# A fused two-block kernel: another order of rounding and remainders in the up half of its MLP

**Profile.** The page is one execution under the profiler, slowest core; times in us unless marked ns, Lnnn a source line. Parts: engine busy times, 40 slices in busy tenths (PEclk is TensorE's granted clock), DMA queues, the critical chain, the costliest instruction groups (busy, mean ns, idle before and its releaser), DMA issues.

```text
span 3457.3 us, 57768 instructions
## 1 busy us (share of the span) xinstructions
PE 3283.2 (95%) x23026; PEld 2687.1 (78%) x23026; DVE 2166.8 (63%) x3283; ACT 1183.7 (34%) x1550; POOL 188.6 (5%) x298
## 2 busy tenths in 40 slices
PE   6899989989998899998999999998999999999998
PEld 3674676457777799987888888886888788888887
DVE  2185654663333565667777777787656767667767
ACT  1212021022222321234434343444544543444344
POOL 0000000111222100000000000000000000000000
PEclk9999999999999999999999999999999999999999
DMA  9864624722112477754676767673444556656654
GB/s 364 327 230 170 264 105 158 292 92 84 71 44 84 190 309 307 292 185 158 246 263 235 272 229 282 231 268 122 158 153 176 172 193 234 235 187 229 233 177 151
DMA packets 99280, 706.33 MB, mean 204 GB/s; under 512 B 11008, under 2 KB 11008, under 8 KB 17920
## 3 DMA queue, kind: packets, MB, share of 16 engines
q1 hardware_dynamic: 74880, 523.27, 41.5%
q0 software_dynamic: 23184, 169.88, 13.3%
q10 hardware_dynamic: 1008, 10.23, 0.7%
HBM read 697.05 MB, written 6.29 MB: 203 GB/s over the span
## 4 chain that ended last, share of the span: by engine, by line
PE 76%; DVE 9%; issue 6%; ACT 4%; DMA 3%; DVEq 0%; ACTq 0%; SPq 0%; POOLq 0%
PE ps L2352 25%; PE ps L2351 13%; PE ps L535 10%; PE ps L966 6%; PE ps L2086 3%; ACT rows_parts L2310 3%; PE ps L355 2%; PE ps L1542 2%; PE ps L2348 2%; PE ps L2068 2%; PE ps L2067 2%; PE ps L2069 2%; PE ps L1556 1%; DVE work L2196 1%; DMA ring<-in_conv_u 1%
## 5 line engine op out<-in xcount | busy, mean ns | idle before, releaser
L2352 PE MATMUL ps<-hT_parts,rows_parts 128*128 128x512 f32 x3210 | 1129.8, 394 | 0.0
L2351 PE MATMUL ps<-hT_parts,ring_parts 128*128 128x256 f32 x3210 | 900.7, 281 | 2.0 <-DVE hT_parts L2324 2.0
L2315 DVE TENSOR_TENSOR ring_parts<-ring,rows_parts 128x2048 fp32r<-128x2048 f32 (+1 forms) x340 | 769.6, 2264 | 208.6 <-ACT rows_parts L2310 207.2
L2310 ACT ACTIVATE rows_parts<-ring 128x2048 fp32r<-128x2048 f32 (+1 forms) x340 | 643.8, 1895 | 414.9 <-DMA ring<-in_mlp_u 167.6
L2352 PEld LDWEIGHTS ps<-hT_parts,rows_parts 128*128 128x128 f32 x3210 | 603.5, 188 | 125.6
L2351 PEld LDWEIGHTS ps<-hT_parts,ring_parts 128*128 128x128 f32 x3210 | 608.0, 189 | 12.9 <-DVE hT_parts L2324 3.2
L2352 PE MATMUL ps<-work_parts,rows_parts 128*128 128x512 f32 x1616 | 573.3, 396 | 0.0
L2351 PE MATMUL ps<-work_parts,ring_parts 128*128 128x256 f32 x1616 | 453.1, 280 | 4.6 <-DVE work_parts L2540 4.6
L535 PE MATMUL ps<-hT,ring 128*128 128x512 f32 (+1 forms) x1088 | 374.2, 505 | 7.4 <-ACT work L1294 4.3
L2352 PEld LDWEIGHTS ps<-work_parts,rows_parts 128*128 128x128 f32 x1616 | 303.6, 188 | 68.2
L535 PEld LDWEIGHTS ps<-hT,ring 128*128 128x128 f32 x1088 | 206.0, 190 | 173.8 <-issue 162.1
(11 more groups left out here) (444 smaller groups left out, 3784.3 us busy)
## 6 DMA issues: line engine op xcount, KB each, us to landing
ring<-in_mlp_u SPq DMA_DIRECT2D x128, 1024.0 KB, 4.9
ring<-in_ffn_u SPq DMA_DIRECT2D x88, 1024.0 KB, 4.8
rows<-in_mod_r POOLq DMA_DIRECT2D x64, 1024.0 KB, 5.2
ring<-in_gate_u SPq DMA_DIRECT2D x64, 1024.0 KB, 6.7
work<-in_ada_r POOLq DMA_DIRECT2D x64, 1024.0 KB, 5.1
ring<-in_in_u SPq DMA_DIRECT2D x36, 1024.0 KB, 4.8
ring<-in_mod_u SPq DMA_DIRECT2D x32, 1024.0 KB, 7.7
rows<-in_ada_r POOLq DMA_DIRECT2D x32, 1024.0 KB, 7.6
```

The source lines that it names most:

```text
L2310: act.activation(unit_high(u)[:, 0:size], slot(u)[:, 0:size], ACT.Copy).then_inc(hi_done, 1)
L2315: dve.tensor_tensor(ring_parts[:, u % SLOTS, 0:size], slot(u)[:, 0:size], unit_high(u)[:, 0:size].bitcast(F32), ALU.subtract)\
L2351: pe.matmul(ps[:, b, low_half], low, top(kt), start=False, stop=False)
L2352: mm = pe.matmul(ps[:, b, :], high, both(kt), start=False, stop=kt == kts - 1)
```

**Timings so far.**

| what | value |
|---|---|
| median of 3 runs | 3455.66 us (3454.62 to 3462.45) |
| the profiled execution | 3459.0 us, span 3457.3 us |
| TensorE (PE) busy | 3283.2 us, 95% of the span |
| VectorE (DVE) busy | 2166.8 us, 63% |
| ScalarE (ACT) busy | 1183.7 us, 34% |
| weight remainder, L2315 | 2264 ns each |
| weight rounding, L2310 | 1895 ns each |
| weight unit of the MLP, issue to landing | 4.9 us |

**Task.**

```python
D_MODEL = 2048
SEQ = 256
D_FF = 4 * D_MODEL

def sq_relu_mlp(h, w_up, w_down):
    return jnp.square(jax.nn.relu(h @ w_up)) @ w_down
```

**Patch.** ScalarE, in the up half: `round_unit` moves ahead of the wait for the square and the activation's rounding, except at n = 15, where it stays behind them. VectorE, in the up half: `rest_unit` moves from the head of the turn to between the square and the wait for the rounded activation; at n = 15 it moves behind the activation's remainder. The down half keeps its order.

```diff
@@ scalar @@
                         if n < KT:
                             act.wait_ge(act_split, q * KT + (n + 1))
                             small_out(act, seg_mlp + n, n % MLP_BANKS, rl[:, n % 2:n % 2 + 1, :], FIRST, up_half, q * (2 * KT))
+                        if n != KT - 1:
+                            round_unit(act, seg_mlp + n + AHEAD_ACT, q * (2 * KT))
+                        if n < KT:
                             act.wait_ge(sqr_done, q * KT + (n + 1))
                             act.activation(act_high[:, n:n + 1, :], rl[:, n % 2:n % 2 + 1, :], ACT.Copy).then_inc(act_hi, 1)
-                        round_unit(act, seg_mlp + n + AHEAD_ACT, q * (2 * KT))
+                        if n == KT - 1:
+                            round_unit(act, seg_mlp + n + AHEAD_ACT, q * (2 * KT))
@@ vector @@
-                        if n:
+                        if n >= KT:
                             rest_unit(dve, seg_mlp + n + AHEAD_DVE, q * (2 * KT))
                         if n < KT:
                             r = rl[:, n % 2:n % 2 + 1, :]
                             large_add(dve, q * KT + (n + 1), b, r, SECOND, up_half)
                             dve.wait_ge(bk.free[b], q * MLP_USES + (use + 1))
                             dve.scalar_tensor_tensor(r, r, 0.0, r, ALU.max, ALU.mult).then_inc(sqr_done, 1)
+                            if 0 < n < KT - 1:
+                                rest_unit(dve, seg_mlp + n + AHEAD_DVE, q * (2 * KT))
                             dve.wait_ge(act_hi, q * KT + (n + 1))
                             dve.tensor_tensor(act_low[:, n:n + 1, :], r, act_high[:, n:n + 1, :].bitcast(F32), ALU.subtract).then_inc(act_split, 1)
+                            if n == KT - 1:
+                                rest_unit(dve, seg_mlp + n + AHEAD_DVE, q * (2 * KT))
```

**Effect.** Change in run time: -0.38%.

With the change the kernel takes 3443.83 us (median of 5 runs, 3441.43 to 3451.62); the kernel before, beside it, 3455.66 us (5 runs, 3454.36 to 3462.45). The ratio of the two sets of runs is 0.9962, 95% interval 0.9946 to 0.9977: 0.4% faster; by the two medians alone it is 0.3%.

The account below looks back on a forecast made before the run. TensorE was taken to bound the squared-ReLU MLP, its idle time being what can be won: 8.2 + 4.6 - 1 = 11.8 us off 3455.7 gives 3443.9 us. Predicted 3444 us, range 3440 to 3451.

Parts of the forecast that it names:

- TensorE's idle time is all there is to win: Squared-ReLU MLP: TensorE bounds the kernel, so only its idle time, 8.2 us and 4.6 us, can be won.
- The ring: Up halves: ScalarE and VectorE wait on each other, 5.38 us a turn, 6.50 with a late column; 16 turns make 90.6 us.
- nothing is ever caught up: Up halves: sixteen turns take 90.6 us, as much as TensorE needs, so VectorE reaches the last activations late.
- VectorE's turn shrinks to its own work, and it then waits for TensorE: Up halves: VectorE's turn falls from 5.38 to 3.5 us, with a column from 6.50 to 6.0; TensorE no longer waits.
- Up halves: An up half of 16 units took 2.1 us more than undisturbed; about 8.2 us in all to be won.
- the start of the first quarter: First quarter's start, where two units end together: may lose about 1 us.
- the mechanism that the prediction named for the other side: Up units: ScalarE's rounding waits for late weight transfers, stalling both engines; 0.3 us more in each of 64 gives 3475 us.
- The last activations of each up half: Last activation has its weight work behind it after the change, so 4.6 us of TensorE's waits should go too.
- The sum: Whole kernel: 8.2 + 4.6 - 1 = 11.8 us of 3455.7 saved, so 3443.9 us.

**Why the prediction was right, and where its reason fell short.**

**The outcome and its main cause.** The change saved 11.8 us by the medians; by the two traces the MLP alone became 12.4 us shorter: 8.1 us in the up halves of quarters 2 to 4, 5.0 us in the four down halves, less 0.8 us in the first up half. The main cause: at the start of quarters 2 to 4 VectorE stood idle for 6.3 to 7.3 us at its loop's jump back and began 5.7 to 5.8 us late, and in the old order ScalarE and VectorE waited for each other in a ring (5.38 us a turn, 6.50 with a late column, mean 5.66) that could not make this up against TensorE's 5.59 us a unit. The new order gives VectorE slack, so that the late start is absorbed. Two runs on the kernel before, in its old order, show that it takes both. With VectorE's loop written out, so without the jump, its MLP stretch fell from 717.1 to 704.2 us; with the late columns' product cut to 16 of 2048 columns, so with a shorter turn, it fell to 704.1 us. The change gave 704.7 us.

**TensorE's idle time is all there is to win: right.** Its busy time stayed (3283.2 and 3284.9 us); its waits in the MLP fell from 19 for weight remainders and 4 for last activations, 11.0 us, to 2 waits of 2.6 us. That is 8.4 of the 12.4 us; a disturbed unit also ran longer than its wait (6.19 us with a wait of 0.42 us, against 5.59 us undisturbed).

**The ring, in which ScalarE's weight rounding waited for VectorE's square and VectorE for the rounded weights, with a turn as long as TensorE's unit: half right.** It was real, and cutting it worked. That "nothing is ever caught up" was right too. But the prediction took it as the reason why VectorE is late, and left out what made it late; with a timely start the same ring kept quarters 2 to 4 at 89.4 us, without a wait. Over the 16 units of an up half the ring falls some 1.2 us behind TensorE (16 times 5.66 against 89.4 us), which alone costs nothing: started in time, VectorE stayed 3.3 to 5.1 us ahead from the fourth unit to the last but one of an up half (quarter 3, loop written out). So the ring was a missing reserve and not by itself the cause. The trace had the missing piece, three idle times of VectorE put down to "issue", 20.4 us in all.

**VectorE's turn shrinks to its own work, and it then waits for TensorE: right.** Forecast were 3.5 us, and 6.0 us with a late column. In the changed kernel add, square, weight remainder and activation's remainder took 3.4 us (2190.74 to 2194.16 us), 6.0 us with a column; VectorE then waited 2.17 us for the copy of a result that TensorE had just finished.

**Both engines' parts of the change: one would do.** ScalarE's part alone (weights rounded ahead of the activation) took the stretch to 703.1 us and the kernel to 3444.65 us beside 3460.45. VectorE's part alone took it to 708.0 us: after each jump ScalarE still rounded the fourth unit's weights behind the first square, and TensorE waited 1.5 to 1.6 us.

**Up halves, forecast to give 8.2 us less 1 us for the start of the first quarter: total right (7.3 us), parts off.** Quarters 2 to 4 gave 2.6 to 2.8 us each and not 2.1, since an undisturbed up unit takes 5.59 us; the prediction had used 5.63 us from a down half. The first quarter was to gain 0.9 us net and lost 0.8. ScalarE, timeline of the changed kernel there:

```profile
1616.56 0.40 ACT L2514 ACTIVATE work_parts<-work 128x256 fp32r<-128x256 f32 x1
1616.87 0.37 ACT L2395 ACTIVATE work<-ps 128x256 f32<-128x256 f32 x1
1622.08 1.92 ACT L2310 ACTIVATE rows_parts<-ring 128x2048 fp32r<-128x2048 f32 x1 [4.85 <-DMA ring<-in_mlp_u]
1623.91 0.40 ACT L2514 ACTIVATE work_parts<-work 128x256 fp32r<-128x256 f32 x1
```

The weight rounding waits 4.85 us for its transfer, and the activation's rounding, whose square was long ready, waits behind it. VectorE is held up in turn, and TensorE waits 1.47 and 1.08 us. This is the mechanism that the prediction named for the other side, a late transfer stalling both engines; TensorE was made to wait by it only at this place. Here the first two units end together and their slots are filled again at the same time. The changed kernel issued both transfers within 1.4 us, and GpSimd one of the same size for a late column beside them. Weight transfers issued in 1612 to 1620 us (KB each, median us from issue to landing, 4.9 over the whole kernel):

```profile
ring<-in_mlp_u SPq DMA_DIRECT2D x2, 1024.0 KB, 9.3
```

With the order of before in the first turns of each quarter the first up half took 80.0 us in place of 81.5, so part of the loss comes from the new order. That the transfers slow each other down is inferred from their times alone.

**The last activations of each up half, forecast to give 4.6 us in the down halves: size right (5.0 measured), reason wrong.** The prediction credited the weight work being placed behind the last activation. With that done alone, the kernel took 3461.11 us beside 3460.45, and the stretch stayed at 717.1 us: TensorE waited 1.0 to 1.3 us for the pushed-back weight remainder. The waits went in the run with ScalarE's part alone, which leaves VectorE's last turn in the old order; they also went, but for the first quarter's, with VectorE's loop written out in the kernel before.

**The sum: luck in its exactness.** 11.8 us were predicted, 11.8 measured by the medians. The ratio of the runs puts the gain at 13 us, with an interval of 8 to 19 us, and the kernel before had a median of 3460.45 us in another set of runs. Within the MLP, where the trace finds 12.4 us, errors of +1.8 us in the up halves of quarters 2 to 4, +0.4 us in the last activations and -1.7 us in the first quarter largely cancelled.

**What to carry to other kernels.**

When an engine's turn is about as long as the bottleneck's, look for where it starts late, not only at its rate: an idle time put down to "issue" at the head of a loop is such a place, and writing out the loop of that one engine may be worth as much as reordering its work. Where engines wait on each other in order, start what depends only on a transfer ahead of what depends on the partner, but check the places where the transfer itself is late, since all behind it then waits too. A wait at the end of a stretch may be only the delay of the whole stretch coming to light; reordering its last turn then just moves the wait.

**What the runs showed of the hardware.**

The jump back of VectorE's long loop cost 6.3 to 7.3 us of idle time in the kernel before and up to 7.7 us in the other runs, three times, and two instruction packets (0.02 MB) were moved in each of these times. With the loop written out the idle times were gone, and over 1600 to 2340 us that instruction queue moved 9 packets in place of 20. In the changed kernel two 1 MB weight transfers issued within 1.4 us of each other, beside one of GpSimd, took 7.4 and 11.1 us to land; the median over the kernel is 4.9 us. An undisturbed unit of the same matmuls took 5.59 us in the up half and 5.63 us in the down half, at a granted clock of 1.00 (the higher of TensorE's two levels, 2.4 GHz) in all eight halves of the kernel before; why they differ stays open.
